# Memory keys in plain fp32 with three banks, token turns in two pairs of banks, and half the values moved between keys and scores

## The diff under test

In the memory stage the keys are computed by plain fp32 matmuls from the raw weights and a scaled copy of mem, with nothing split; their results go through three banks in place of two. The copy of mem is rounded and its low part formed afterwards, each in one operation for all tiles, ahead of the values. The squares of mem are added by three tensor additions in place of a reduction. Turned tokens alternate between two pairs of banks, one tile of x after each of the steps 1 to 8. GpSimd takes over the copies of the core's own tokens. Loads of x and of weights are interleaved from the start, and the weight splits are shared out anew. The bias tables of the dilated branch are issued by SyncE in place of ScalarE.

In the differential heads the first half of the values is projected ahead of the scores, in place of between the two halves of the scores, the turned halo is made one head later, and the even heads' outputs come one step later. The diff, cut to its core (the consumers' sides follow the same order):

```diff
@@ -110,13 +110,13 @@
 def is_split(n):
 
     if n < W_DIL:
-        return True
+        return n >= W_MEM + NK
     if n < W_DIFF:
         return (n - W_DIL) % 9 in (0, 6)
     return n < W_GATE and (n - W_DIFF) % 6 not in (1, 5)
 
 
-SPLIT_TILES = ([n for n in range(W_DIL)] + [dil_tile("k", 0, h) for h in range(DIL_H)] + [dil_tile("v", 0, h) for h in range(DIL_H)]
+SPLIT_TILES = ([n for n in range(W_MEM + NK, W_DIL)] + [dil_tile("k", 0, h) for h in range(DIL_H)] + [dil_tile("v", 0, h) for h in range(DIL_H)]
                + [n for n in range(W_DIFF, W_GATE) if is_split(n)])
...
@@ -151,10 +151,10 @@
 
 GATES_EARLY = 4
 
-X_UNDER = (1, 2, 4, 5, 7, 8, 10, 11)
-X_SUMS = 12
-
-START = W_DIL + 2
+X_AFTER = 1
+MEM_BANKS = 3
+
+BY_POOL, BY_DVE, BY_ACT = 2, NK, NK + 2
 
 TURN_BLOCK = 32
...
+
+            def load_tables():
+
+                sp.wait_ge(own_normed, 1)
+                for stored in xt_out:
+                    sp.wait_ge(stored, 16 * NK // 2)
+                for h in range(DIL_H):
+                    rows = slice(32 * h, 32 * h + 32)
+                    by_class = bias_dil.rearrange("(i r) n -> i r n", r=4)
+                    sp.dma_start(dl_raw[0][rows], by_class[:, :, 0:DIL_N[0]]).then_inc(dil_table_in, 16)
+                    for g in (1, 2):
+                        sp.dma_start(dl_raw[g][rows], by_class[:, 0, DIL_AT[g]:DIL_AT[g] + DIL_N[g]]).then_inc(dil_table_in, 16)
+                sp.dma_start(dl_raw_h, bias_dil_halo).then_inc(dil_table_in, 16)
...
 
+            sp.dma_start(col[:, :], columns).then_inc(const_in, 16)
             load_mem(0)
-            sp.dma_start(col[:, :], columns).then_inc(const_in, 16)
             fill_ring(0)
             load_mem(1)
             fill_ring(1)
+            sp.dma_start(idn[:, :], ident).then_inc(idn_in, 16)
+            load_x(0)
             fill_ring(2)
-            sp.dma_start(idn[:, :], ident).then_inc(idn_in, 16)
+            load_x(1)
             sp.dma_start(lam_rows.rearrange("p i e -> p (i e)"), lambdas).then_inc(lam_in, 16)
-            for k in range(NK):
+            fill_ring(3)
+            load_x(2)
+            load_x(3)
+            fill_ring(4)
+            load_x(4)
+            for k in range(len(x_slot), NK):
+                fill_ring(k)
                 load_x(k)
-                fill_ring(3 + k)
             to_own = RING_AT["w", dil_tile("q", 1, 0)] + RAW
-            for i in range(3 + NK, to_own):
+            for i in range(NK, to_own):
...
+            def copy_own(k):
+
+                pool.wait_ge(x_in[k], 16)
+                pool.tensor_scalar(h_own[:, k, :], x_slot[k % len(x_slot)][:, POS_Q:S], col[:, C_MIX + k:C_MIX + k + 1], None,
+                                   ALU.mult).then_inc(own_joined, 1)
+
+            pool.wait_ge(mem_scaled, NK)
+            pool.tensor_scalar(mn_hi[:, :, :], mn_f[:, :, :], 1.0, 1.0, ALU.mult, ALU.mult).then_inc(mem_hi, 1)
+            pool.wait_ge(const_in, 16)
+            copy_own(0)
+            root(mem_rt, mem_ms, 1, mem_root)
+            for k in range(1, NK - 2):
+                copy_own(k)
+            for i in range(BY_POOL):
+                split(SPLIT_TILES[i])
+                copy_own(NK - 2 + i)
+            root(x_rt, x_ms, 1, x_root)
             for i, n in enumerate(SPLIT_TILES):
-                if not by_dve(i):
+                if i >= BY_DVE:
                     split(n)
-                if i == 2:
-                    root(mem_rt, mem_ms, 1, mem_root)
-                if i == W_DIL - 1:
...
@@ -793,37 +839,50 @@
 
 
             pe.wait_ge(const_ok, 4 + DIL_H)
-            everything = slice(0, MEM)
+
+            def mem_keys(n):
+                key = ("mk", n)
+                pe.wait_ge(*loaded(W_MEM + n))
+                wait_bank(key)
+                for k in range(NK):
+                    if n == 0:
+                        pe.wait_ge(mem_scaled, k + 1)
+                    last = pe.matmul(pj(key, MEM), raw_tile(W_MEM + n)[:, k, :], mn_f[:, k, :], start=(k == 0), stop=(k == NK - 1))
+                last.then_inc(pj_ready, 1)
 
             def mem_sums():
-                pe.wait_ge(mem_sum, 1)
-                token_sums(5, [sq_mem], (0, P), P).then_inc(mem_ss, 1)
+                pe.wait_ge(mem_sum, 3)
+                token_sums(MEM_BANKS, [mem_sqs[:, 0, :]], (0, P), P).then_inc(mem_ss, 1)
 
             def mem_rows_spread():
-                pe.wait_ge(idn_in, 16)
...
-                if k:
-
-                    pe.wait_ge(xt_free, k)
+                if k == 0:
+                    pe.wait_ge(idn_in, 16)
+                if k >= 2:
+
+                    pe.wait_ge(xt_free, k - 1)
                 for b in range(NB):
-                    last = pe.transpose(ps[:, TB + b // 4, b % 4 * P:(b % 4 + 1) * P], x_slot[k % len(x_slot)][:, 4 * (b % 2) + b // 2:S:NB],
+                    last = pe.transpose(ps[:, turned_x(k) + b // 4, b % 4 * P:(b % 4 + 1) * P], x_slot[k % len(x_slot)][:, 4 * (b % 2) + b // 2:S:NB],
                                         idn[:, :])
                 last.then_inc(xt_full, 1)
 
             def x_rows_spread():
                 pe.wait_ge(x_root, 1)
+
+                pe.wait_ge(xt_free, NK - 1)
                 for b in range(NB):
-                    last = spread(SC + b // 4, x_rt[:, b:b + 1], (b % 4) * P, P)
+                    last = spread(TB + b // 4, x_rt[:, b:b + 1], (b % 4) * P, P)
                 last.then_inc(x_spread, 1)
...
-                    pe.wait_ge(*ready(NK + 2 * v + i))
+                    pe.wait_ge(*ready(2 * v + i))
                 wait_bank(key)
                 values_by_token(pj(key, 2 * P), mn_hi, mn_lo, slice(j * P, (j + 1) * P), W_MEM + NK + 2 * v).then_inc(pj_ready, 1)
 
-            under = {1: mem_sums, 2: mem_rows_spread, X_SUMS: x_sums}
+            under = {2: mem_sums, 3: mem_rows_spread, 11: x_sums, 13: x_rows_spread}
             for n in range(2 * NK):
-                if n == 0:
-                    pe.wait_ge(mem_lo, NK)
                 if n < NK:
-                    project(("mk", n), W_MEM + n, mn_hi, mn_lo, everything)
+                    mem_keys(n)
                 else:
+                    if n == NK:
+                        pe.wait_ge(mem_lo, 1)
                     mem_values((n - NK) // 2, n % 2)
                 if n in under:
                     under[n]()
-                if n - 1 in X_UNDER:
-                    x_turn(X_UNDER.index(n - 1))
+                if 0 <= n - X_AFTER < NK:
+                    x_turn(n - X_AFTER)
 
             def window(ap, first, end):
...
@@ -1056,21 +1113,38 @@
             weigh(2)
             weigh(3)
             project_own(("q", 0), diff_tile("q", 0))
-            project(("k", 0, 1), diff_tile("k", 0), h_hi, h_lo, slice(HALF, S))
             for h in range(DIL_H):
                 dil_out(h)
+                if h == 1:
+                    project(("k", 0, 1), diff_tile("k", 0), h_hi, h_lo, slice(HALF, S))
 
             for h in range(DIFF_H):
                 if h:
                     steps = diff_steps(h - 1)
-                    project(("k", h, 0), diff_tile("k", h), h_hi, h_lo, slice(0, HALF), steps)
+                    project(("k", h, 0), diff_tile("k", h), h_hi, h_lo, slice(0, HALF),
+                            [] if h % 2 else [lambda: None, lambda: None, lambda: diff_out(h - 2)])
                     project_own(("q", h), diff_tile("q", h))
                     project(("k", h, 1), diff_tile("k", h), h_hi, h_lo, slice(HALF, S), steps)
                     assert not steps
                     if h % 2 == 0:
                         diff_out(h - 1)
 
+                def pair_values(i):
+
+                    key, n = ("v", h, i), diff_tile("v", h // 2 * 2)
+                    for j in range(0 if h % 2 or i else 2):
+                        pe.wait_ge(*ready(SPLIT_NO[n + j]))
+                    wait_bank(key)
+                    for j in range(2):
+                        b = 4 * (h % 2) + 2 * i + j
+                        last = values_by_token(ps[:, FILL[key] % 2, 2 * P * j:2 * P * (j + 1)], h_hi, h_lo, slice(b * P, (b + 1) * P), n)
+                    last.then_inc(pj_ready, 1)
+
+                pair_values(0)
+                if h:
+
                     pe.wait_ge(df_max, 2 * h)
+
                 def halo_scores(i):
                     key = ("h", h, i)
...
@@ -1319,8 +1374,14 @@
                 last.then_inc(x_lo, 1)
 
 
-            dve.wait_ge(mem_sq, 1)
-            dve.tensor_reduce(sq_mem, mem_sqs[:, :, :].rearrange("p k m -> p m k"), AX_X, ALU.add).then_inc(mem_sum, 1)
+            def add_mem_squares():
+                dve.wait_ge(mem_sq, 1)
+                for i, half in enumerate((4, 2, 1)):
+                    if i:
+                        dve.wait_ge(mem_sum, i)
+                    dve.tensor_tensor(mem_sqs[:, 0:half, :], mem_sqs[:, 0:half, :], mem_sqs[:, half:2 * half, :], ALU.add).then_inc(mem_sum, 1)
+
```

(147 more changed lines are left out.)

23 lines of the change are left out of this document (10 added, 13 removed).

## What the kernel has to compute

```python
SEQ, D_MODEL, N_MEM, DIFF_HEADS = 1024, 1024, 256, 8
h = rmsnorm(x, mix_norm_g[l])
proj = h @ w_in[l]                       # q, k, v of both branches, and gates
# differential attention, per head: two softmax maps, causal, ALiBi
s = einsum('bhcqe,bhcke->bhcqk', qb, kh) * scale - slopes * dist
p = softmax(where(dist >= 0, s, NEG))
o = einsum('bhqk,bhke->bhqe', p[:, :, 0] - lam * p[:, :, 1], vh)
# cross-attention: keys and values of the memory
mn = rmsnorm(mem, mem_norm_g[l])
mk, mv = jnp.split(mn @ w_ckv[l], 2, axis=-1)
```

## The kernel as it stood

| what | before |
| --- | --- |
| time, median of 2 runs (lowest, highest) | 764.46 us (760.63, 768.3) |
| the profiled execution: its own time | 767.49 us |
| its span, slowest core (fastest) | 765.4 us (746.6 us) |
| mean granted TensorE clock of the slowest core (fastest) | 0.947 (0.982) |
| PE busy | 712.1 us, 93% |
| DVE busy | 373.4 us, 49% |
| ACT busy | 220.3 us, 29% |
| POOL busy | 195.1 us, 25% |

### One profiled run, no edit

One profiled execution on the slowest core, in us unless ns is written; L12 is line 12 of the kernel. 1 busy time (PEld: TensorE's weight loads), 2 busy tenths in 40 slices (PEclk: granted clock), 3 DMA queues, 4 the chain that ended last, 5 costly groups with the idle time before them and its releaser, 6 DMA issues.

```text
span 765.4 us, 12326 instructions; the slowest of 8 cores (746.6 to 765.4 us)
## 1 busy us (share of the span) xinstructions
PE 712.1 (93%) x5113; PEld 661.1 (86%) x5113; DVE 373.4 (49%) x750; ACT 220.3 (29%) x464; POOL 195.1 (25%) x116
## 2 busy tenths in 40 slices
PE   1988999989999998999999999999998999999996
PEld 1988998989989898888897888889998979999895
DVE  4786642213555614465456546634221232576675
ACT  4748312223142002222121221221111113433333
POOL 4642340044530024051025005000100002444352
PEclk9977788878999999999999999999999999999999
DMA  8767479440422653102103012003799978799960
GB/s 254 241 195 249 124 248 298 142 123 2 160 89 76 229 169 134 56 7 105 56 0 111 5 51 110 2 27 108 221 329 317 327 294 274 269 298 303 309 226 29
DMA packets 43544, 125.68 MB, mean 164 GB/s; under 512 B 3936, under 2 KB 15072, under 8 KB 42976
## 3 DMA queue, kind: packets, MB, share of 16 engines
q1 hardware_dynamic: 33488, 115.18, 45.8%
q10 hardware_dynamic: 10000, 9.71, 4.1%
HBM read 118.05 MB, written 6.82 MB: 163 GB/s over the span
## 4 chain that ended last, share of the span: by engine, by line
PE 69%; DVE 13%; DMA 8%; ACT 4%; issue 4%; ACTq 1%; POOL 1%; SPq 0%; DVEq 0%; POOLq 0%
PE ps L1160 11%; PE ps L763 8%; PE ps L833 5%; DMA tail_raw<-w_stream 5%; PE ps L835 5%; PE ps L834 5%; PE ps L745 4%; PE ps L747 4%; PE ps L746 4%; PE ps L906 3%; PE ps L972 3%; PE ps L893 2%; DVE mm L1739 2%; PE ps L777 2%; DMA raw<-w_stream 2%
## 5 line engine op out<-in xcount | busy, mean ns | idle before, releaser
L648 POOL TENSOR_TENSOR w_lo<-raw,w_hi 128x1024 fp32r<-128x1024 f32 x35 | 92.6, 2652 | 36.5 <-ACT w_hi L1794 34.5
L1160 PEld LDWEIGHTS ps<-xg,tail_raw 128*128 128x128 f32 x832 | 96.3, 190 | 1.4
L1160 PE MATMUL ps<-xg,tail_raw 128*128 128x130 f32 x832 | 97.2, 275 | 0.0
L646 POOL TENSOR_SCALAR w_hi<-raw 128x1024 fp32r<-128x1024 f32 x23 | 26.0, 1132 | 229.0 <-PE ps L835 128.1
L833 PE MATMUL ps<-w_hi,h_hi 128*128 128x256 f32 x256 | 74.7, 292 | 2.6 <-POOL w_lo L648 1.9
L834 PE MATMUL ps<-w_lo,h_hi 128*128 128x256 f32 x256 | 73.2, 286 | 0.0
L835 PE MATMUL ps<-w_hi,h_lo 128*128 128x256 f32 x256 | 73.0, 285 | 0.0
L763 PE MATMUL ps<-h_own,raw 128*128 128x130 f32 x576 | 71.0, 282 | 0.7 <-DVE qp_lo L1414 0.5
L763 PEld LDWEIGHTS ps<-h_own,raw 128*128 128x128 f32 x576 | 69.4, 197 | 2.2 <-issue 1.7
L723 POOL TENSOR_TENSOR d_lo<-tail_raw,d_hi 128x1024 fp32r<-128x1024 f32 x22 | 52.6, 2392 | 53.9 <-ACT d_hi L2107 53.9
L1739 DVE TENSOR_TENSOR mm<-cv,ab 128x128 f32<-128x128 f32 x22 | 48.2, 2191 | 31.0 <-ACT cv L2100 31.0
(11 more groups left out here) (299 smaller groups left out, 1602.3 us busy)
## 6 DMA issues: line engine op xcount, KB each, us to landing
tail_raw<-w_stream SPq DMA_DIRECT2D x102, 512.0 KB, 7.2
raw<-w_stream SPq DMA_DIRECT2D x84, 512.0 KB, 4.9
x_by_token<-attn ACTq DMA_DIRECT2D x8, 512.0 KB, 4.8
wk<-w_stream SPq DMA_DIRECT2D x8, 512.0 KB, 10.1
raw<-x_by_token SPq DMA_DIRECT2D x8, 512.0 KB, 4.6
attn<-x SPq DMA_DIRECT2D x6, 512.0 KB, 8.1
attn<-mem SPq DMA_DIRECT2D x2, 512.0 KB, 7.5
x_more<-x SPq DMA_DIRECT2D x2, 512.0 KB, 12.3
```

The lines of the kernel that those rows point to most:

```text
L646: pool.tensor_scalar(hi, raw_tile(n), 1.0, 1.0, ALU.mult, ALU.mult).then_inc(w_rounded, 1)
L648: pool.tensor_tensor(lo, raw_tile(n), hi.bitcast(F32), ALU.subtract).then_inc(w_ready, 1)
L1160: last = pe.matmul(ps[:, pair_bank(key), j * Q:(j + 1) * Q], raw_tile(n)[:, k, :], source[:, k, :], start=(k == 0), stop=(k == NK - 1))
```

## Expected

The change was taken to act mainly on the first 100 us, the memory stage, where TensorE has little real slack. Terms: -11 + 4 + 1 - 2.5 = -8.5 us, so about 756 us, range 745 to 766.

## Timing with the edit

Run time went down by 2.6%.

| what | before | after |
| --- | --- | --- |
| median of the timed runs (lowest) | 760.6 us (758.39), 10 runs | 756.94 us (738.89), 11 runs |
| ratio, 95% interval | 1 | 0.9737 (0.9694 to 0.9779) |
| the profiled execution: own time, span | 767.49, 765.4 us | 740.8, 739.0 us |
| fastest core of the profiled execution | 746.6 us | 728.6 us |

The change makes the kernel 2.6% faster, about 20 us (0.0263 x 760.6). In six of the eleven runs after, some cores were granted a lower clock, and they lie between 757 and 771 us; the median holds them, the ratio doesn't. The forecast was about 756 us (8.5 us less than 764.46), within a range of 745 to 766.

What follows compares the result with a forecast made beforehand.

Steps and rivals of the forecast that it cites:

- the tables' queue is off the path: Bias tables of the dilated branch: the queue that loads them does not affect the time; no term in the sum.
- an earlier start and missing waits: Memory stage: first matmul sooner, rstd wait and a few us of waits around token turns gone; 11 us off for both.
- plain fp32 keys: Memory stage: 64 fp32 matmuls at 0.44 us replace 192 in three passes at 0.38 us per three; 4 us more TensorE work.
- The head start: Memory stage: first matmul waits for the scaled copy alone, not eight low parts of mem; starts about 5 us sooner.
- the wait for the rstd row: Memory stage: TensorE's 3.8 us wait should go, as keys need no split weights and have three banks.
- Given back behind the stage: Stage behind the memory stage: fed by the same busy queue, so part of the head start is lost; 1 us added.
- moving values ahead of the scores: Differential heads: removes at most TensorE's 2.9 us of waits for keys' low parts; counted as 2.5 us off.
- The strongest way to the other side: Memory stage: fp32 keys mostly at half clock cost twice, queue cannot deliver weights and tokens together; head start used up, 768 us.

## Review

### Why the prediction was right in its direction and wrong in its size

The main cause of the measured outcome, 20 us less (ratio 0.9737, 0.9694 to 0.9779), is the sum of two larger changes and a small one: the rebuilt memory stage, the issues of the bias tables moved from ScalarE to SyncE, and the new order of the differential heads. With all but the new memory stage the kernel had a ratio of 0.9873 (0.9832 to 0.9914), so 10 of the 20 us come without it. With the new memory stage alone its two comparable runs took 753.34 and 757.58 us against a median of 763.14 us, about 8 us. Moving the issues alone shortened the stretch in which they stood by 6 to 7 us, but the time of the slowest core by only 3.4 us (ratio 0.9955, 0.9911 to 0.9999); the difference stays open.

**The step that failed: "the tables' queue is off the path".** The prediction put moving the issues at nothing and gave no row for it. What counted was the engine that issues. ScalarE spent 7.8 us on thirteen issues, 0.45 to 0.85 us each, between the groups of absorbed queries (dilated queries multiplied by key weights), and behind them stood the rounding of the queries that TensorE needed next. TensorE waited 3.3 to 4.8 us, and on the core with 4.8 us it was then granted 0.83 of its clock over ten us, which costs up to 1.7 us more. With the issues moved alone, the stretch from the end of the memory stage to the near scores took 91.2 us and 90.4 us in two traces where it had taken 97.3 us. The wait was in the list of TensorE's waits before, on the slowest core with 3.4 us as the longest, put down to a low part of the queries that VectorE computes. Following it back through VectorE, which itself waited for ScalarE, shows an idle time of ScalarE under "issue": 7.02 us on that core, 7.64 us on the one with the wait of 4.8 us. The Trainium skill says in "DMA: Bandwidth & Descriptors", section "Issuing engines are not separate DMA queues", that more issuing engines only save the sequencer's time to initiate a DMA, "which is usually small relative to the DMA itself". The trace agrees: an issue of 0.45 to 0.85 us is small beside the median of 4.1 to 6.0 us from issue to landing. But thirteen stood in a row ahead of work that was awaited, and so it was the issuing time, not the transfers, that cost.

**The clock.** On the core whose wait was 4.8 us, the granted clock was 1.00 up to the wait and 0.83 over the ten us behind it, that is, at the lower of the two levels (1.2 of 2.4 GHz) for part of them. After the change TensorE was busy throughout the same stretches of that core, and the clock stayed at 1.00. "TensorE: Matmul & The Clock Gate", section "HAM oscillation — how this bites in real kernels", in the Trainium skill describes the same: waits between bursts let the clock fall, and the next burst begins slow. The trace agrees: up to 6.5 us were lost by a wait of 4.8.

**The memory stage: right within a microsecond.** Forecast were 11 us off for an earlier start and missing waits, and 4 us on for plain fp32 keys: 7 us net for the stage. It ended 6.1 us sooner (95.0 to 88.9 us). On the mean over the cores at a high clock it was 6.2 us, and this can be split. TensorE's waits fell by 10.2 us (27.8 to 17.6), near the 11 forecast; the first key matmul, which was to come about 5 us sooner, came 5.9 us sooner (14.7 to 8.8 us). The work grew by 5.2 us and not by 4, and this is the term of the stage that was mis-sized: a plain fp32 matmul of 256 columns took 0.43 to 0.45 us, as forecast, but the three fp32r passes that it replaced took 0.35 us and not 0.38. The lowered clock (one less the granted share, times the length) cost 1.2 us less, 6.2 us where it had been 7.4, for which nothing was forecast. What is called work here is the rest of the stage's length.

The head start itself didn't last through the keys. On core 0 the first key matmul came 9.0 us sooner (16.9 to 7.9 us), but the keys ended only 1.4 us sooner (54.1 to 52.7 us): they are dearer, and seven tiles of x are now turned among them where it had been four. TensorE's waits within the keys stayed at 4.7 us: the wait for the rstd row (4.1 us) went, but the waits for ScalarE's copies of turned tiles, 3.6 us among the values before, are 4.7 us among the keys now. The rest was won in the values, which hold fewer turns (54.1 to 95.8 us before, 52.7 to 89.6 us after).

**Given back behind the stage: wrong in sign.** With the new memory stage alone the next stretch was 3.5 us shorter (93.8 against 97.3 us), not 1 us longer. These are medians; on the mean over the cores at a high clock it was 2.6 us shorter. Of them 1.6 us are waiting: TensorE waited 0 to 2.1 us for the keys' weights, where it had been 1.8 to 3.0 us. About 1 us is the lowered clock, which cost 2.6 us there where it had been 3.7. So the interleaved loads did not set the next ones back.

**The differential heads: the number right, the mechanism only in part.** Forecast were 2.5 us, since moving values ahead of the scores would remove 2.9 us of waits for keys' low parts. The stretch is 3.1 us shorter, and 2.6 us with the new order and the old memory stage. The 2.9 us of waits did go. But the values moved ahead now wait for weights split by GpSimd, 3.9 us where it had been 0.9 us on one core, and 2.7 us with the old memory stage. So the waits that the profile lists became no shorter, and that the number came out is partly luck. What made the stretch shorter all the same isn't shown.

**The range.** The whole change was forecast as 8.5 us, and the traces give 18 us (6.1 + 9.0 + 3.1); the missing 10 are the tables' 6 to 7 and the 3.5 us behind the memory stage. With them the time fell below 745 us, the lower end of the range.

The strongest way to the other side, fp32 keys at half clock with a queue that can't feed both, was seen only in parts. The granted clock was 0.68 from 40 to 50 us on core 0, but it had been 0.66 there before. The DMA engines were full from 20 to 40 us (1.02 to 1.03 on three cores), but the waits for ScalarE's copies, 4.7 us on core 0, had been 3.6 us before.

### What to carry to other kernels

Issuing a DMA is work of the engine that issues it: here thirteen loads on ScalarE's queue were 8 us in which it computed nothing, and the engine that waited for it paid, twice where its clock fell behind the wait. Follow each wait of the bottleneck engine back through the engine it names, until an engine is found that was truly busy or issuing. An earlier start of a stage is worth what its end shows and no more: of the 9 us by which one core began sooner, 1.4 us were left at the end of the keys, since they had become dearer and had taken in more of the turns.

### What was not expected of the hardware

- A DMA issue of these tables took 0.42 to 1.1 us on ScalarE's and SyncE's queues (the 13 in 7.8 us and in 9.7 us), and issuing a store of 512 KB took 0.37 us, no more than one of a small table (129 KB).
- A store of 512 KB took 18.39 us beside loads that kept the DMA engines at 1.02, where the median of the eight on that core was 5.5 us. Before the change single ones took up to 17.3 us as well.
- Two groups of cores differ after the change: spans of 737.4 to 739.0 us on the even ones and of 728.6 to 730.3 us on the odd ones. It begins in the memory stage, which ends at 89.6 to 90.8 us and at 85.8 to 88.2 us. The odd ones but core 5 wait 0.9 us for the low part of the values' weights, the others 4.2 to 4.3 us. In other runs of the same kernel some cores change sides; why wasn't tried.
- Across runs and chips the mean granted clock of a core ranged from 0.81 to 0.99 for the same kernels. What decides it stays open.
